# A hybrid decoder layer on eight cores: 16 projection tiles multiplied as plain fp32, and tile work placed on both sides of a step's own first work

## The chip, the cores and the metric

The kernel runs on the 8 cores of one Trainium2 chip. The metric is the time of the slowest core, in microseconds, median over runs. The cores share nothing while they run: each writes its own rows of the output.

## What is computed

One decoder layer over 1024 tokens and 16 meta tokens, of 1024 features, all in fp32:

```python
u = rmsnorm(h, norm_mix_g)
qa, ka, va, qr, kr, vr, gr_out, g_a, g_r = split(u @ w_in)      # w_in: 1024 x 11264
y_da = diff_attention(qa, ka, va, ...)       # 8 heads, two softmaxes each, ALiBi, then rms by head
y_ret = head_rms(retention(qr, kr, vr)) * silu(gr_out)          # 4 heads of 256 / 512, decay
merged = sigmoid(g_a) * (y_da @ w_proj_da) + sigmoid(g_r) * (y_ret @ w_proj_ret)
h = h + merged @ w_out
u = rmsnorm(h, norm_mlp_g)
h = h + square(relu(u @ w_up)) @ w_down      # 1024 -> 4096 -> 1024
out = rmsnorm(h, final_norm_g)[meta:]
```

In the names of the kernel `w_proj_da` is wd, `w_proj_ret` is wr, `w_out` is wo.

## The kernel before

**Work of a core.** A core owns 128 tokens, 16 of each block of 128, so that all cores have the same share of the causal work. It computes the keys of all tokens for the differential attention (steps `K`), its own queries (`qr`, `qa`), folds of the retention's queries into the key weights (`t`, `score`), the four gates of its tokens (`gate`, 32 tiles), the attention's logits and probabilities (`S`, `T`, one pair for each head), the retention applied to the tokens first and to the weights second (`retU`, `retV`), the same for the attention's values (`daU`, `daV`), the three projections (`wr`, `wd`, `wo`) and the MLP (`up`, `down`, four chunks of 1024 hidden features). `yrT`, `ydT`, `mT`, `uT` and `fT` are transposes on TensorE, whose results ScalarE and VectorE copy from PSUM.

**Precision.** TensorE multiplies fp32 data in one of two ways. Most products are made in three passes of fp32r (lines 674 to 676): each operand is split into a rounded part and its rest, `hi` and `lo`, and hi*hi, hi*lo and lo*hi are added. The weights arrive as tiles of 128 x 1024 (512 KB). For each, ScalarE writes the rounded part `w_hi` (line 1045, `high_part`), then VectorE writes the rest `w_lo` (line 662, `low_part`), and only then may TensorE start on the tile. For a tile that `is_plain` names (line 161), neither is made: TensorE multiplies the raw tile as fp32 (line 698). Each matmul of that kind shows as two records of 128 x 512 in the trace. Before, these are the eight tiles of daV and six of the first gate.

**What sets the order.** `make_plan` (line 80) writes out a list of 279 steps, PLAN, in TensorE's order; the end of each adds 1 to the semaphore `pe_step`. ScalarE and VectorE walk through the same list. At a step they may have *first work*, which depends on earlier steps (a split of probabilities `a_hi`, `a_lo`, listed in `A_SPLIT_AT`; the gates' functions at retU 3), and *own work*, which waits for the step's end and reads its result from PSUM. Between these stand the splits of the weight tiles and of the token tiles (`x_hi`, `x_lo`). Each engine works strictly in the order of its list, so where a split stands decides both when the tile is there and what waits behind it.

Where splits stand is decided when the program is built, by `place_tiles` (line 265), which simulates the two engines with the durations in `scalar_work`, `vector_work`, `SCALAR_FIRST` and `VECTOR_FIRST`, and with step begins `BEGIN` from `step_ns`. Class `Queue` (line 238) keeps the engine's own work; `put` (line 250) returns the step at which a tile stands. A tile placed at step i stands ahead of everything that the engine does at step i, its first work too.

**Loads.** SyncE starts the loads in one order, STREAM, that of first use. A tile goes to a cell of SBUF, and its load waits for the step behind which the cell is free. In the same queue stand five others, among them the residual `x_res` (`load_own`), which is issued ahead of the first tile whose cell comes free at or after the step "wd half" 0.

**Projections.** `wd` multiplies the transposed attention output `ydT`, `wo` the transposed merged branches `mT`. Both are copied from PSUM by ScalarE into `ydT_hi`, `mT_hi`, and VectorE makes `ydT_lo`, `mT_lo`. The last tiles are multiplied half by half ("wd half", "wd lead": lines around `last_tiles`), so that VectorE can work on the first half of the columns in the meantime.

**The end.** After the last half of `down`, VectorE adds to `h_own`, ScalarE sums its squares, and VectorE computes 1/rms in 13 operations of one column (an integer guess and three Newton steps), multiplies by it and by the gain, and SyncE stores the two halves.

## Time and profile before

| | us |
|---|---|
| median of 3 runs | 593.36 (589.92, 593.36, 605.26) |
| the profiled execution's own time | 590.05 |
| its span on the slowest core, 6 | 588.2 |
| spans of cores 0 to 7 | 580.5, 587.1, 586.9, 580.5, 583.5, 587.5, 588.2, 580.1 |
| TensorE busy in the span | 543.1 (92%) |
| TensorE weight loads | 453.1 (77%) |
| VectorE busy | 383.8 (65%) |
| ScalarE busy | 316.1 (54%) |
| bytes moved | 110.71 MB, mean 188 GB/s |

The stages on core 6, by the ends of steps: keys, queries, folds and gates of the first part, scores and first heads to 251.8; the last heads to 293.7; retention to 358.7; attention values with `wr` to 454.5; wd and wo to 487.7; MLP to 580.1; the end to 588.2. All times below are of this execution and this core, counted from the start of its span. The mean granted clock of TensorE over the span is between 0.967 and 0.982 of full speed on the eight cores.

### The profile page before, as it was taken

What the parts mean: (1) busy time and instruction counts of PE and PEld (TensorE: products, weight loads), DVE (VectorE), ACT (ScalarE), POOL (GpSimd) and SP (SyncE); (2) the same over time, 40 slices, a digit from 0 to 9 for tenths busy, and PEclk for the clock granted to TensorE, in tenths of its full rate; (3) what the DMA queues carried; (4) which work ended last, traced back from release to release, by engine and by line L of the source; (5) the groups of instructions that cost most, each with busy time, mean ns of one, the idle gap of its engine ahead of it and who ended that gap; (6) DMA issues with size and microseconds to landing.
All of it is one profiled execution on the core that took longest, in us unless ns stands there. A gap on an engine that the chain in (4) does not pass through costs nothing.

```text
span 588.2 us, 7094 instructions; the slowest of 8 cores (580.1 to 588.2 us)
## 1 busy us (share of the span) xinstructions
PE 543.1 (92%) x2716; PEld 453.1 (77%) x2716; DVE 383.8 (65%) x514; ACT 316.1 (54%) x412; POOL 0.2 (0%) x4
## 2 busy tenths in 40 slices
PE   1999899999999999989996999999999869999994
PEld 1987576998789779856785787888888657888883
DVE  3997572565467666769565575624426858999995
ACT  4875462614534653366678356314326647877771
POOL 0000000000000000000000000000000000000000
PEclk9999999999999899978897899999999989999998
DMA  7999655013130131496482435564329999999941
GB/s 223 328 337 327 234 158 162 1 42 138 37 108 21 53 107 47 126 293 180 170 286 72 163 132 183 201 221 160 122 74 304 320 337 313 328 345 328 320 192 37
DMA packets 30530, 110.71 MB, mean 188 GB/s; under 512 B 3520, under 2 KB 3776, under 8 KB 30368
## 3 DMA queue, kind: packets, MB, share of 16 engines
q1 hardware_dynamic: 30496, 110.25, 56.8%
q8 instruction: 22, 0.36, 0.2%
q14 instruction: 12, 0.10, 0.1%
HBM read 109.71 MB, written 0.52 MB: 187 GB/s over the span
## 4 chain that ended last, share of the span: by engine, by line
PE 75%; DVE 8%; DMA 8%; ACT 6%; issue 3%; SPq 0%; DVEq 0%; ACTq 0%
PE psum L674 21%; PE psum L675 20%; PE psum L676 20%; DMA x_res<-in_x_own 3%; PE psum L806 3%; DVE w_lo L662 3%; DMA w_raw<-in_w 3%; PE psum L805 3%; PE psum L714 2%; PE psum L908 2%; DMA xt_raw<-in_xt 2%; PE psum L698 1%; PE psum L812 1%; ACT w_hi L1045 1%; DVE xt_raw L1322 1%
## 5 line engine op out<-in xcount | busy, mean ns | idle before, releaser
L662 DVE TENSOR_TENSOR w_lo<-w_raw,w_hi 128x1024 fp32r<-128x1024 f32 x170 | 199.1, 1220 | 47.7 <-ACT w_hi L1045 47.1
L1045 ACT ACTIVATE w_hi<-w_raw 128x1024 fp32r<-128x1024 f32 x170 | 174.2, 1057 | 71.2 <-DMA w_raw<-in_w 42.0
L674 PE MATMUL psum<-xt_hi,w_hi 128*128 128x348 f32 x192 | 63.6, 331 | 12.1 <-DVE xt_lo L1311 12.1
L675 PE MATMUL psum<-xt_lo,w_hi 128*128 128x348 f32 x192 | 62.6, 326 | 0.0
L676 PE MATMUL psum<-xt_hi,w_lo 128*128 128x348 f32 x192 | 62.6, 326 | 0.0
L674 PEld LDWEIGHTS psum<-xt_hi,w_hi 128*128 128x128 f32 x192 | 36.9, 192 | 13.6 <-issue 13.0
L674 PE MATMUL psum<-w_hi,xo_hi 128*128 128x512 f32 x84 | 37.8, 451 | 2.0 <-DVE w_lo L662 2.0
L1110 ACT ACTIVATE z<-z,few 128x1044 f32<-128x1044 f32 x16 | 18.7, 1166 | 36.1 <-DVE few L1390 35.9
L1385 DVE CUSTOM_DVE_ANT_0 z<-psum,bias 128x1044 f32<-128x1044 f32 x16 | 19.9, 1245 | 27.1 <-PE psum L806 27.1
L675 PEld LDWEIGHTS psum<-xt_lo,w_hi 128*128 128x128 f32 x192 | 36.8, 192 | 0.0
L676 PEld LDWEIGHTS psum<-xt_hi,w_lo 128*128 128x128 f32 x192 | 36.8, 192 | 0.0
L676 PE MATMUL psum<-w_hi,xo_lo 128*128 128x512 f32 x84 | 35.6, 423 | 0.0
L675 PE MATMUL psum<-w_lo,xo_hi 128*128 128x512 f32 x84 | 35.5, 422 | 0.0
L674 PE MATMUL psum<-a_hi,x_hi 128*128 128x512 f32 (+2 forms) x88 | 31.7, 360 | 0.0
L675 PE MATMUL psum<-a_lo,x_hi 128*128 128x512 f32 (+2 forms) x88 | 31.1, 354 | 0.0
L676 PE MATMUL psum<-a_hi,x_lo 128*128 128x512 f32 (+2 forms) x88 | 31.1, 354 | 0.0
L1045 ACT ACTIVATE a_raw<-psum,few 128x96 f32<-128x96 f32 (+3 forms) x40 | 10.3, 350 | 31.8 <-PE psum L812 31.8
L674 PE MATMUL psum<-w_hi,uT_hi 128*128 128x512 f32 x64 | 25.4, 396 | 0.4 <-issue 0.4
L674 PE MATMUL psum<-w_hi,fT_hi 128*128 128x512 f32 x64 | 25.2, 394 | 0.0
L675 PE MATMUL psum<-w_lo,uT_hi 128*128 128x512 f32 x64 | 25.1, 392 | 0.0
L675 PE MATMUL psum<-w_lo,fT_hi 128*128 128x512 f32 x64 | 25.0, 391 | 0.0
L676 PE MATMUL psum<-w_hi,fT_lo 128*128 128x512 f32 x64 | 25.0, 391 | 0.0
...
## 6 DMA issues: line engine op xcount, KB each, us to landing
...
```

The costliest lines, as they stand in the source:

```text
L662: return engine.tensor_tensor(lo[:, :], raw[:, 0:lo.shape[-1]], hi[:, :].bitcast(F32), ALU.subtract)
L674: nc.tensor.matmul(out, st_hi, mv_hi, start=first, stop=False)
L675: nc.tensor.matmul(out, st_hi, mv_lo, start=False, stop=False)
L676: return nc.tensor.matmul(out, st_lo, mv_hi, start=False, stop=last)
L698: mm = nc.tensor.matmul(psum[:, OWN_BANKS[half], :], xo_gain[:, k, :], w_raw[tile][:, halves[half]], start=k == 0, stop=k == KT - 1)
L714: mm = nc.tensor.transpose(psum[:, bank, n * P:(n + 1) * P], src, ident[:, :])
L805: nc.tensor.matmul(out, q_hi[:, c, h, :], ks[h % 2][c][:, part], start=True, stop=False)
L806: mm = nc.tensor.matmul(out, q_lo[mine, h, :], ks[h % 2][c][mine, part], start=False, stop=True)
L908: mm = nc.tensor.matmul(psum[:, 4 + h // 4, (h % 4) * P:(h % 4 + 1) * P], pud[d % 2][:, h, :], w_raw[tile][:, h * P:(h + 1) * P], start=d ...
L1045: return nc.scalar.activation(dst, src, func, scale=scale)
L1110: nc.scalar.activation(z[:, c, 0:LQ], z[:, c, 0:LQ], ACT.Exp, bias=nb[:, c:c + 1], scale=DA_SCALE, accum_out=esum[:, c:c + 1]).then_inc(S[ ...
L1385: nc.vector.tensor_tensor_reduce(z[:, c, 0:LQ].rearrange("p (n k) -> p n k", n=3), psum[:, SCORE_BANKS[0]:SCORE_BANKS[0] + 3, 0:PART], bia ...
```

## The change

1. `is_plain` names wd and wo too: their 16 tiles are multiplied as fp32, with one transposed operand each, `ydT` and `mT`. Their `w_hi` and `w_lo` and the four operations for `ydT_lo` and `mT_lo` are gone.
2. `Queue` has two slots for a step, 2i and 2i + 1: a tile may stand ahead of the step's first work, or between the first work and the step's own. The loops of ScalarE and VectorE call `round_until` and `rests_until` at both places. In the order that results all tiles stand at the second.
3. On VectorE the rests of the next head's keys (`low_keys`) stand behind the first half of a head's logits, where they stood behind the second.
4. At retU 3 ScalarE computes only the silu of `gate_out`. The two sigmoids, and the load of the table for the root, stand at daU 3; VectorE waits for them at the last `wr`.
5. Two cells of SBUF open at other steps, two close at other steps, and `x_res` is issued behind ydT 1 in place of wd half 0.
6. The end: the root is taken on ScalarE, with a reciprocal and one Newton step on VectorE, the gain is multiplied in ahead, and the result is scaled and stored in two parts of 640 and 384 columns, the second by ScalarE and its own DMA queue.
7. Durations in the planner's tables follow these edits.

```diff
 def is_plain(tile):
-    return tile[0] == "daV" or tile[:2] == ("gate", 0) and tile[2] < 6
+    return tile[0] in ("daV", "wd", "wo") or tile[:2] == ("gate", 0) and tile[2] < 6
...
-        return {0: (0, 2000), 3: (0, 1250)}.get(s[2]) if s[1] >= 2 else None
+        return {0: (100, 2550), 3: (0, 1250)}.get(s[2]) if s[1] >= 2 else None
...
-                ("T", DA_HEADS - 1): 1050, ("retU", 3): 4500, ("qr", 4): 1250, ("score", 2): 2150, ("score", 4): 2150,
+                ("T", DA_HEADS - 1): 1050, ("retU", 3): 3200, ("daU", 3): 5000, ("qr", 4): 1250, ("score", 2): 2150, ("score", 4): 2150,
...
             if s in first:
-                self.own.append((BEGIN[i], first[s], i))
+                self.own.append((BEGIN[i], first[s], 2 * i))
             if work(s):
                 after, ns = work(s)
-                self.own.append((BEGIN[i + 1] + after, ns, i))
+                self.own.append((BEGIN[i + 1] + after, ns, 2 * i + 1))
...
-        under_way = int(np.searchsorted(BEGIN, start, side="right")) - 1
-        return start, max(min(under_way, step, most), self.last + 1, least)
+        under_way = 2 * int(np.searchsorted(BEGIN, start, side="right")) - 1
+        return start, max(min(under_way, slot, most), self.last + 1, least)
...
-        cells += [(w_at + 4 * PITCH, ("S", 6, 1), ("retU", 0), "k_lo", DA_HEADS),
-                  (hi_at, ("S", 6, 1), ("retU", 1), "k_lo", DA_HEADS),
+        cells += [(w_at + 4 * PITCH, ("gate", 2, 2), ("retU", 0), "kf", DA_HEADS),
+                  (hi_at, ("gate", 2, 3), ("retU", 1), "k_lo", DA_HEADS),
...
-            ("down", 2 * KT), ("uT", 0), ("uT", 0), ("wd half", 0), ("wr", 2 * KT - 1), ("mT", 0)))]
+            ("down", 2 * KT), ("uT", 0), ("uT", 0), ("ydT", 0), ("wr", 2 * KT - 1), ("mT", 0)))]
...
-                      (("wd half", 0), load_own), (("down", 2 * KT), load_gain)]
+                      (("ydT", 1), load_own), (("down", 2 * KT), load_gain)]
...
+            def plain_row(bank, st, tile, half, first, last):
+                pe.wait_ge(raw_in[sem_of[tile]], 16 * turn_of[tile])
+                return nc.tensor.matmul(psum[:, bank, :], st, w_raw[tile][:, halves[half]], start=first, stop=last)
...
             for i, step in enumerate(PLAN):
-                while tile and split_at[tile][0] == i:
-                    high_part(tile)
-                    tile = next(waiting, None)
+                round_until(2 * i)
...
                 if step == ("retU", 3):
-                    act.wait_ge(S["gate_out"], 8)
+                    copy(gate_out[:, :, :], gate_out[:, :, :], func=ACT.Silu).then_inc(S["sig"], 1)
+                if step == ("daU", 3):
                     for branch in (gate_a, gate_r):
-                        copy(branch[:, :], branch[:, :], func=ACT.Sigmoid)
-                    copy(gate_out[:, :, :], gate_out[:, :, :], func=ACT.Silu).then_inc(S["sig"], 1)
+                        copy(branch[:, :], branch[:, :], func=ACT.Sigmoid).then_inc(S["sig"], 1)
+
+                    copy(e_sd[:, 1:2], ones[:, 0:1], func=ACT.Sqrt)
                 if step in A_SPLIT_AT:
...
                         high_probs(a_hi, a_raw, j, slice(DA_AT[j], DA_AT[j + 1])).then_inc(S["a_hi"], 1)
+                round_until(2 * i + 1)
...
-                    if n[1] and 2 <= n[0] + 1 < DA_HEADS:
+                    if n[1] == 0 and 2 <= n[0] + 1 < DA_HEADS:
                         low_keys(n[0] + 1)
...
+                    dve.wait_ge(S["e_sd"], 1)
+                    link(nc.vector.reciprocal(e_rs[:, 0:1], e_sd[:, 0:1]))
+                    link(nc.vector.tensor_tensor(e_nt[:, 0:1], e_rs[:, 0:1], e_rs[:, 0:1], ALU.mult))
+                    link(nc.vector.scalar_tensor_tensor(e_nt[:, 0:1], e_nt[:, 0:1], -0.5, e_ms[:, 1:2], ALU.mult, ALU.mult))
+                    nc.vector.scalar_tensor_tensor(e_rs[:, 0:1], e_nt[:, 0:1], 1.5, e_rs[:, 0:1], ALU.add, ALU.mult)\
+                        .then_inc(S["e_rs"], 1)
+                    dve.wait_ge(S["e_rs"], 1)
+                    dve.wait_ge(S["o_gain"], 2)
+                    nc.vector.tensor_scalar(out_st[:, out_parts[0]], out_st[:, out_parts[0]], e_rs[:, 0:1], None,
+                                            ALU.mult).then_inc(S["fin"], 1)
```

ScalarE's list between the steps retU 1 and retU 2, before. Here `w_raw_121` and `122` are the tiles retV(1,0) and retV(1,1), 123 and 124 are retV(2,0) and retV(2,1), 125 and 126 retV(3,0) and retV(3,1); `pur_hi` is the own work of a retU step, and `a_hi` is first work:

```order
L1045 ACTIVATE a_hi<-a_raw 128x1024
L1045 ACTIVATE pur_hi_637<-psum,vecs 128x512
L1045 ACTIVATE w_hi_470<-w_raw_122 128x1024
L1045 ACTIVATE x_hi_596<-x_raw_597 128x896
L1045 ACTIVATE w_hi_471<-w_raw_123 128x1024
L1045 ACTIVATE w_hi_472<-w_raw_124 128x1024
L1045 ACTIVATE a_hi<-a_raw 128x896
L1045 ACTIVATE pur_hi_636<-psum,vecs 128x512
```

The same place in the changed kernel:

```order
L1064 ACTIVATE a_hi<-a_raw 128x1024
L1064 ACTIVATE w_hi_454<-w_raw_122 128x1024
L1064 ACTIVATE x_hi_564<-x_raw_565 128x896
L1064 ACTIVATE pur_hi_605<-psum,vecs 128x512
L1064 ACTIVATE w_hi_455<-w_raw_123 128x1024
L1064 ACTIVATE w_hi_456<-w_raw_124 128x1024
L1064 ACTIVATE a_hi<-a_raw 128x896
```

A `w_hi` and an `x_hi` have moved ahead of the `pur_hi`.

ScalarE's list at retU 3, before:

```order
L1045 ACTIVATE x_hi_606<-x_raw_607 128x896
L1045 ACT_TABLE_LOAD
L1045 ACTIVATE gate_a<-gate_a 128x1024
L1045 ACTIVATE gate_r<-gate_r 128x1024
L1045 ACT_TABLE_LOAD
L1045 ACTIVATE gate_out<-gate_out 128x2048
L1045 ACTIVATE a_hi<-a_raw 128x768
L1045 ACTIVATE pur_hi_637<-psum,vecs 128x512
```

and in the changed kernel:

```order
L1064 ACTIVATE w_hi_458<-w_raw_126 128x1024
L1064 ACTIVATE x_hi_574<-x_raw_575 128x896
L1064 ACT_TABLE_LOAD
L1064 ACTIVATE gate_out<-gate_out 128x2048
L1064 ACTIVATE a_hi<-a_raw 128x768
L1064 ACTIVATE pur_hi_605<-psum,vecs 128x512
```

One of the two table loads and the two operations on `gate_a` and `gate_r` are gone from there.

VectorE's list from the split of probabilities at retU 2 on, before (the two rows that follow it are the next `pur_lo` and `w_lo_304<-w_raw_126`):

```order
L1303 TENSOR_TENSOR a_lo<-a_raw,a_hi 128x896
L1311 SCALAR_TENSOR_TENSOR pur_lo_638<-psum,vecs,pur_hi_636 128x512
L662 TENSOR_TENSOR w_lo_299<-w_raw_121,w_hi_469 128x1024
L662 TENSOR_TENSOR w_lo_300<-w_raw_122,w_hi_470 128x1024
L662 TENSOR_TENSOR x_lo_598<-x_raw_597,x_hi_596 128x896
L1303 TENSOR_TENSOR a_lo<-a_raw,a_hi 128x768
L1311 SCALAR_TENSOR_TENSOR pur_lo_639<-psum,vecs,pur_hi_637 128x512
L662 TENSOR_TENSOR w_lo_301<-w_raw_123,w_hi_471 128x1024
L662 TENSOR_TENSOR w_lo_302<-w_raw_124,w_hi_472 128x1024
L662 TENSOR_TENSOR x_lo_603<-x_raw_602,x_hi_601 128x896
L662 TENSOR_TENSOR w_lo_303<-w_raw_125,w_hi_473 128x1024
L1303 TENSOR_TENSOR a_lo<-a_raw,a_hi 128x768
```

and in the changed kernel:

```order
L1337 TENSOR_TENSOR a_lo<-a_raw,a_hi 128x896
L666 TENSOR_TENSOR w_lo_299<-w_raw_121,w_hi_453 128x1024
L666 TENSOR_TENSOR w_lo_300<-w_raw_122,w_hi_454 128x1024
L666 TENSOR_TENSOR x_lo_566<-x_raw_565,x_hi_564 128x896
L1345 SCALAR_TENSOR_TENSOR pur_lo_606<-psum,vecs,pur_hi_604 128x512
L666 TENSOR_TENSOR w_lo_301<-w_raw_123,w_hi_455 128x1024
L1337 TENSOR_TENSOR a_lo<-a_raw,a_hi 128x768
L666 TENSOR_TENSOR w_lo_302<-w_raw_124,w_hi_456 128x1024
L666 TENSOR_TENSOR x_lo_571<-x_raw_570,x_hi_569 128x896
L666 TENSOR_TENSOR w_lo_303<-w_raw_125,w_hi_457 128x1024
L1345 SCALAR_TENSOR_TENSOR pur_lo_607<-psum,vecs,pur_hi_605 128x512
L666 TENSOR_TENSOR w_lo_304<-w_raw_126,w_hi_458 128x1024
```

The rests of tiles 121 and 122 stand ahead of the first `pur_lo`, that of tile 123 ahead of the next `a_lo`, and that of tile 126 one `pur_lo` earlier.

## Rows read from the trace of the kernel before

**Rows 1.** Windows, core 6, by stage: busy by engine, clock, DMA share, GB/s.
```profile
251.80:293.70 41.90, 38.26 (x127) 26.56 (x127) 30.64 (x46) 26.79 (x40) 0.00 (x0) 0.80 0.67 214
293.70:358.70 65.00, 57.43 (x290) 49.32 (x289) 39.88 (x44) 39.38 (x49) 0.00 (x0) 0.92 0.50 170
358.70:454.50 95.80, 95.34 (x544) 83.18 (x543) 43.87 (x68) 37.44 (x49) 0.00 (x0) 1.00 0.51 175
454.50:487.70 33.20, 25.98 (x108) 19.95 (x108) 22.07 (x27) 19.38 (x24) 0.00 (x0) 0.95 1.00 329
487.70:580.10 92.40, 92.03 (x420) 75.59 (x420) 83.56 (x88) 65.76 (x78) 0.00 (x0) 1.00 0.85 282
580.10:588.20 8.10, 0.00 (x0) 0.00 (x0) 4.22 (x16) 0.72 (x2) 0.00 (x0) 0.72 0.17 65
```

**Rows 2.** Timeline of PE, score step: start, us, engine, line, op, tiles.
```profile
192.34 0.40 PE L805 MATMUL psum<-ks,q_hi 128*128 128x348 f32 x1 [0.80 <-issue]
```

**Rows 3.** Timeline of PE in the retention: its three waits, in brackets.
```profile
310.73 0.76 PE L674 MATMUL psum<-w_hi,pur_hi 128*128 128x512 f32 x1 [2.85 <-DVE w_lo L662]
...
322.36 0.76 PE L674 MATMUL psum<-w_hi,pur_hi 128*128 128x512 f32 x1 [3.35 <-DVE w_lo L662]
...
334.34 0.50 PE L674 MATMUL psum<-w_hi,pur_hi 128*128 128x512 f32 x1 [1.37 <-DVE w_lo L662]
```

**Rows 4.** Timeline of ACT in the retention.
```profile
303.71 2.00 ACT L1045 ACTIVATE w_hi<-w_raw 128x1024 fp32r<-128x1024 f32 x2
305.60 0.94 ACT L1045 ACTIVATE a_hi<-a_raw 128x896 fp32r<-128x896 f32 x1
...
312.19 1.28 ACT L1045 ACT_TABLE_LOAD   x1
313.48 1.06 ACT L1045 ACTIVATE gate_a<-gate_a 128x1024 f32<-128x1024 f32 x1
...
315.49 1.28 ACT L1045 ACT_TABLE_LOAD   x1
316.79 1.91 ACT L1045 ACTIVATE gate_out<-gate_out 128x2048 f32<-128x2048 f32 x1
318.61 0.82 ACT L1045 ACTIVATE a_hi<-a_raw 128x768 fp32r<-128x768 f32 x1
```

**Rows 5.** Timeline of DVE in the retention.
```profile
306.58 1.09 DVE L1303 TENSOR_TENSOR a_lo<-a_raw,a_hi 128x896 fp32r<-128x896 f32 x1 [2.42 <-ACT a_hi L1045]
...
309.37 2.35 DVE L662 TENSOR_TENSOR w_lo<-w_raw,w_hi 128x1024 fp32r<-128x1024 f32 x2
...
319.46 0.96 DVE L1303 TENSOR_TENSOR a_lo<-a_raw,a_hi 128x768 fp32r<-128x768 f32 x1 [6.74 <-ACT a_hi L1045]
...
321.00 2.35 DVE L662 TENSOR_TENSOR w_lo<-w_raw,w_hi 128x1024 fp32r<-128x1024 f32 x2
```

**Rows 6.** Timeline of PE: plain fp32 rows, and fp32r rows in the MLP.
```profile
67.44 3.67 PE L698 MATMUL psum<-w_raw,xo_gain 128*128 128x512 f32 x8 [0.78 <-ACT rbc L1045]
...
575.78 0.40 PE L674 MATMUL psum<-w_hi,fT_hi 128*128 128x512 f32 x1
...
579.71 0.39 PE L676 MATMUL psum<-w_hi,fT_lo 128*128 128x512 f32 x1
```

**Rows 7.** PE's waits in the projections (timeline), and the chain's transfer (start, us).
```profile
468.86 0.50 PE L674 MATMUL psum<-w_hi,mT_hi 128*128 128x512 f32 x1 [2.33 <-DVE mT_lo L1303]
...
474.73 0.69 PE L714 MATMUL psum<-ident,merged 128*128 128x128 f32 x2 [2.85 <-DVE merged L1511]
...
465.52 18.53 DMA x_res<-in_x_own
```

**Rows 8.** Timeline of the tail.
```profile
580.14 0.75 DVE L1549 SCALAR_TENSOR_TENSOR h_own<-psum,few,h_own 128x512 f32<-128x512 f32 x1 [1.32 <-PE psum L676]
581.80 0.16 DVE L1555 TENSOR_TENSOR few<-few 128x1 f32<-128x1 f32 x1 [0.92 <-ACT junk L1213]
...
584.31 1.41 DVE L1559 SCALAR_TENSOR_TENSOR out_st<-h_own,few,g_fin 128x512 f32<-128x512 f32 x2
```

More of the change, by code:

```diff
@@ L373 @@
     "fT_lo": "their rest is there", "o_sum": "half of the last sum is there", "o_sum_sq": "ScalarE summed its squares",
-    "fin": "half of the result is there", "out": "half of the result is stored",
+    "o_gain": "VectorE put the last gain on half of the sum", "e_rs": "the last 1 / rms is there",
+    "e_part": "half of the mean square is there", "e_sd": "ScalarE took the root of the whole",
+    "fin": "VectorE's part of the result is there", "fin_act": "ScalarE's part of the result is there", "out": "half of the result is stored",
 }
@@ L1582, in _ @@
                 if k == 0:
[L1583 to L1584 removed]
+                    low_part(dve, nc.vector, waiting.pop(0)).then_inc(S["w_lo"], 1)
                 if k >= 3:
@@ L1594, in _ @@
             for i, step in enumerate(PLAN):
-                while tile and low_at[tile][0] == i:
-                    low_part(dve, nc.vector, tile).then_inc(S["w_lo"], 1)
-                    tile = next(waiting, None)
+                rests_until(2 * i)
                 if step in (("score", 3), ("score", 5)):
```

175 lines of the change are left out of this document (94 added, 81 removed).

## The prediction, as it was recorded before the changed kernel ran

> **What bounds the kernel now.** I read the windows by stage first, then TensorE's timeline in the stages where its busy time falls short of the stage, then the rows of ScalarE and VectorE just before each wait. The stages [rows 1] differ. From 358.7 to 454.5 TensorE is busy for 95.34 of 95.80 us at full clock, and from 487.7 to 580.1 for 92.03 of 92.40: there only fewer or shorter matmuls help. Three stages are not like that. In the retention, 293.7 to 358.7, it is busy for 57.43 of 65.00 us, at a mean granted clock of 0.92. In the projections, 454.5 to 487.7, it is busy for 25.98 of 33.20, with the DMA engines at share 1.00 and 329 GB/s. In the tail, 580.1 to 588.2, it does nothing. The reader should see that ScalarE (39.38 of 65.00) and VectorE (39.88) are far from full in the retention, so what TensorE waits for there is the order of their work, not its amount.
>
> The three waits of the retention all end with a `w_lo` [rows 3]: 2.85, 3.35 and 1.37 us, 7.57 together, and that is the 65.00 - 57.43. The clock costs on top (1 - 0.92) x 65.00 = 5.2 us at most, and the first matmul behind each long wait takes 0.76, where the same form takes 0.40 at full clock [rows 3, 6].
>
> **The change, part by part.** The span is 588.2 and the profiled execution's own time 590.05, so 1.85 us lie around the span. I sum against 590.05; the median of the runs, 593.36, is 0.6% above it and the lowest run 589.92, so I count the profiled one as an ordinary run.
>
> *Retention.* Two waits come from in-order queues. ScalarE rounds `a_hi` (128x896) at 305.60, behind two `w_hi` that began at 303.71 [rows 4], and VectorE idles 2.42 us for it [rows 5]; then come `pur_lo` at 308.70, which needs a `pur_hi` that ScalarE can only write after the step retU 2 ended (about 307.9), and only then the `w_lo` at 309.37 for which TensorE waits until 310.73. In the changed order the two tiles' rests stand ahead of `pur_lo`, and on ScalarE one `w_hi` and `x_hi` have moved ahead of `pur_hi`, at a time when ScalarE is waiting for TensorE. One `w_hi` and one `x_hi` are about 1.9 (two `w_hi` take 2.00), so `a_hi` begins some 1.7 us earlier (303.9), `a_lo` ends at about 305.8, and the first `w_lo` ends 1.2 later, at 307.0, before TensorE wants it at 307.9 (310.73 - 2.85). The 2.85 goes.
>
> The second: `a_hi` (128x768) starts at 318.61, behind table load (1.28), two sigmoids (from 313.48), a second table load (1.28) and the silu (1.91) [rows 4]; `a_lo` therefore starts at 319.46 after 6.74 idle us [rows 5], and the next `w_lo` at 321.00. Afterwards one table load and the silu stand there. From the end of a `pur_hi` of 0.6 that starts at 307.9: `w_hi` and `x_hi` 1.9, load 1.28, silu 1.85, `a_hi` 0.8, so it ends at 314.3 where it ended at 319.4. The `w_lo` of retV(2,0) stands ahead of `a_lo` now and is ready by 310.5; that of retV(2,1) stands behind it: 314.3 + 0.95 + 1.15 = 316.4. TensorE took 8.3 us for two tiles and retU 3, from 310.73 to 322.36 - 3.35 = 319.0 [rows 3]; at full rate from the start I take 1.5 off (the tiles' first half dozen matmuls, each 0.2 to 0.3 dearer), so from 307.9 it is there at 314.7 and, one tile of 1.4 later, asks at 316.1. So 0.3 of the 3.35 stays, 0.6 with the hand-over. The third (1.37, before retV(3,1)) ends with a `w_lo` that stands behind the `pur_lo` which follows retU 4, the step just done; in the changed order it stands behind that of retU 3: gone. Waits from 7.6 to 0.6 are -7.0. As TensorE no longer idles, the half-rate stretches behind the idle times should go too, all but the one carried in from the attention's end (its clock is 0.80 [rows 1]); of 5.2 I leave 1.7: -3.5. Together **-10.5**. Bounds: -6 (one wait stays, or the clock gives nothing back) to -12.5 (all waits and all clock).
>
> The two sigmoids, with two table loads, now stand at the step daU 3. That is 2 x 1.28 + 2 x 1.0 = 4.6 us in a stage in which ScalarE is busy for 37.44 of 95.80 us [rows 1], and their result is wanted at wr 15, its last step. I cost them at nothing; without cover it would be 4.6.
>
> The row shows the load from 312.19 to 313.47 and the sigmoid at 313.48: nothing lies between [rows 4]. The Trainium skill, "ScalarE: Activation LUTs", section "What ACT_TABLE_LOAD costs", puts a drain of about 1.38 us on top of the 1.283 us of the load. By that rule the silu and `a_hi` would come 1.4 us later, and the retention would save 9.1 in place of 10.5; I go by the row.
>
> *Attention.* At 192.34 a score step waits 0.80 with VectorE behind on `kf` [rows 2]; a `w_lo` stands ahead of it now, and the rests of the next head's keys are made one step sooner. With a little of the clock behind it **-1.0**, bounds 0 and -2.6. In 251.8 to 293.7 (38.26 of 41.90 busy, clock 0.80) nothing in the new order shortens what TensorE waits for: 0, bounds -2 and +2.
>
> *Projections.* A tile in fp32r is six matmuls of 0.231 (17 intervals from 575.78 to 579.71 are 3.93, so 1.39 a tile) [rows 6]. In plain fp32 eight records take 3.67 in all; with one record's 0.6 or so taken as overlapping end, they are spaced 0.43, four to a tile: 1.72. So 0.33 more for each of 16 tiles, +5.2 of TensorE, while 16 `w_hi` of 1.0, 16 `w_lo` of 1.15 and four rests of 0.7 go. But the stage ends with a transfer: `x_res` lands at 465.52 + 18.53 = 484.05 [rows 7], and h, the transposes and the MLP wait for it. Ahead of it in the queue, counted from the step that frees their places (daU 7, in the full stage), are 24 tiles of 512 KB, before and after: wd 4 to 7, wo, up 0, up 1 to 3 before; wd 7, wo, up 0, up 1 to 6 after. At 329 GB/s a tile is 1.59 us, and 24 of them 38 us either way. TensorE idles 33.20 - 25.98 = 7.2 us in the stage, 2.33 of it for `mT_lo`, 2.85 for `merged`; +5.2 fits into that. What follows `x_res` is three half tiles of the last wo step, 6 records of 0.43 in place of 9 of 0.231: +0.5. On ScalarE the two `mT` copies now stand behind splits of up tiles, which wait for their landing; 0.2 for that. **+0.7**, bounds -1 (`x_res` a little sooner) and +5.2 (nothing hidden).
>
> *MLP.* TensorE-bound: 64 tiles x 6 x 0.231 = 88.7 of 92.4; DMA share 0.85. **0**, bounds -1 and +1.
>
> *Tail.* Before: h at 580.14, the square, 13 small VectorE operations from 581.80 to 584.31 (0.193 each), and two output operations of 0.7 [rows 8]. After: one root on ScalarE and five small VectorE operations, of which four follow the root; then one multiply of 640 columns beside ScalarE's 384. From 581.7: root 0.3, hand-over 0.1, four small ones 0.8, hand-over and a multiply 0.7, in place of 2.5 and 1.4: **-2.4** with the first output's transfer starting no later, bounds -1.3 (a dearer reciprocal and root) and -3.
>
> Sum: -10.5 - 1.0 + 0.7 + 0 - 2.4 = -13.2; 590.05 - 13.2 = **576.9**.
>
> **The rivals.** (A) *Retention gives only half*: behind the waits removed, VectorE is next late with another `w_lo`, or the clock stays low because a shorter idle time keeps it so. For it speaks that the planner's own durations decide the order and that the first half of the stage starts at a low clock [rows 1]; against, that both engines have 25 idle us in the stage. Retention -5: 582.4. (B) *Plain tiles are not hidden*: if `x_res` lands earlier than I count, or the `mT` copies wait for landings, the +5.2 shows: 576.9 + 4.5 = 581.4. Against: DMA share 1.00. (C) *The attention's end is shortened too*, by an order that moves ScalarE's `a_hi` and splits: half of its idle and clock loss (3.6 + 0.2 x 41.9 = 12, of which 4): 573. (D) *The clock falls in the MLP*, the other side: the projections' waits, at the same place just before it, grow until TensorE enters the MLP as it leaves the attention, at 0.80 [rows 1]. Then 92.4 x (1/0.8 - 1) = +23: 600. It decides from a mean clock of the MLP below 0.87 (+13). Against: the waits of 2.33 and 2.85 are there before, and the clock of the MLP is 1.00. The Trainium skill, "TensorE: Matmul & The Clock Gate", section "HAM oscillation", describes matmuls that fall to half rate again and again between waits for transfers; in this trace the stage of the projections, the one most bound by transfers, has 0.95.
>
> **How the numbers follow.** Forecast 0.60, A 0.12, B 0.11, C 0.12, D 0.05. About 2% (11.8 us) is what a measurement of this kernel can tell from no change; 2% below 590.05 is 578.2. Of the forecast's 0.60 I put 0.45 under that, since its bounds (retention -6 to -12.5, tail -1.3 to -3) straddle it; with C that is 0.57 faster. Within 2%: 0.15 + A + B + 0.03 of D = 0.41. Slower: 0.02. The range 570 to 587 holds the forecast's bounds and A, B, C, and leaves D out and the far ends of the others, about 0.2.
>
> **What would show it.** Retention: a window of some 55 us with TensorE busy for 54 and a clock near 0.97; no wait over 1 us with a `w_lo` behind it, one ACT_TABLE_LOAD ahead of the silu. If it is still above 60, A. Projections: `x_res` landing about 30 us after the stage's start, still the last to come; if TensorE has no wait there and the stage is 37 us or more, B. MLP: 92 us at 1.00; a clock under 0.87 is D. Tail: about 5.7 us. The prediction fails most easily where a wait that I call gone is only moved to the next tile.

## The result, and the profile after

| | before | after |
|---|---|---|
| median | 591.93 us (4 runs) | 582.81 us (4 runs, 582.45 to 584.07) |
| the profiled execution | 590.05 | 582.70 |
| its span, core 6 | 588.2 | 580.9 |
| spans of cores 0 to 7 | see above | 571.6, 579.1, 571.9, 578.4, 570.5, 577.0, 580.9, 575.1 |

The ratio to before is 0.986, 95% interval 0.982 to 0.990: some 8 us less, where 13.2 were forecast. The forecast leaned, with a chance of 0.57, to a gain of more than 2%; the measured one is 1.4%. The windows of the kernel after, core 6, cut at the same steps as [rows 1], with one window more, since the time moved where the prediction had put nothing. The columns are those of [rows 1]:

```profile
0.00:208.80 208.80, 193.62 (x1013) 164.79 (x1014) 133.10 (x186) 106.93 (x142) 0.20 (x4) 1.00 0.49 153
208.80:259.00 50.20, 45.64 (x213) 38.07 (x211) 26.26 (x42) 19.58 (x31) 0.00 (x0) 0.86 0.31 87
259.00:299.70 40.70, 35.33 (x137) 24.87 (x136) 30.55 (x46) 27.08 (x41) 0.00 (x0) 0.92 0.70 226
299.70:353.20 53.50, 52.79 (x289) 46.51 (x288) 39.77 (x44) 37.26 (x47) 0.00 (x0) 1.00 0.64 208
353.20:448.30 95.10, 95.10 (x545) 83.47 (x544) 36.98 (x61) 32.20 (x44) 0.00 (x0) 1.00 0.59 188
448.30:481.80 33.50, 30.95 (x77) 13.39 (x75) 22.87 (x25) 19.35 (x23) 0.00 (x0) 0.95 0.98 343
481.80:574.40 92.60, 91.91 (x420) 75.69 (x420) 71.55 (x78) 59.69 (x72) 0.00 (x0) 1.00 0.78 262
574.40:580.90 6.50, 0.00 (x0) 0.00 (x0) 2.80 (x8) 1.63 (x4) 0.00 (x0) 0.66 0.21 81
```

The kernel before, core 6, cut at the same steps there (its first window ends at 211.20):

```profile
211.20:250.80 39.60, 39.60 (x213) 33.57 (x211) 26.45 (x42) 18.66 (x31) 0.00 (x0) 1.00 0.38 109
250.80:293.70 42.90, 39.26 (x137) 27.56 (x135) 30.67 (x46) 27.72 (x41) 0.00 (x0) 0.80 0.67 216
```

The second window, from the end of step K(5,3) to that of K(7,3), holds the heads 4 and 5 of the attention. It took 39.60 us without any wait and takes 50.20: 4.56 idle (50.20 - 45.64) and 6.0 more of busy time at a mean clock of 0.86. Everything else is shorter or within 0.3 us:

| from the end of | before | after | difference | forecast |
|---|---|---|---|---|
| start to K(5,3) | 211.2 | 208.8 | -2.4 | -1.0 |
| K(5,3) to K(7,3) | 39.6 | 50.2 | **+10.6** | 0 |
| K(7,3) to T7 (end of the attention) | 42.9 | 40.7 | -2.2 | 0 |
| retention | 65.0 | 53.5 | -11.5 | -10.5 |
| attention values, wr | 95.8 | 95.1 | -0.7 | 0 |
| projections | 33.2 | 33.5 | +0.3 | +0.7 |
| MLP | 92.4 | 92.6 | +0.2 | 0 |
| end | 8.1 | 6.5 | -1.6 | -2.4 |
| sum | 588.2 | 580.9 | -7.3 | -13.2 |

The table is of the slowest core, and core 6 is the dearest case of this window: cores 0 to 5 went from 39.6 to between 45.1 and 45.4, core 7 to 47.8, core 6 to 50.2; the mean of the eight is 46.1, 6.5 more. (The means of the other stages moved like the table: retention 64.4 to 53.6, projections 31.8 to 32.1.) Two waits stand there in TensorE's timeline of the kernel after, core 0, one in each head; the third row is core 6:

```profile
216.06 0.43 PE L817 MATMUL psum<-ks,q_hi 128*128 128x348 f32 x1 [1.76 <-DVE few L1419]
...
237.87 0.42 PE L817 MATMUL psum<-ks,q_hi 128*128 128x348 f32 x1 [1.78 <-DVE few L1419]
```
```profile
216.72 0.42 PE L817 MATMUL psum<-ks,q_hi 128*128 128x348 f32 x1 [1.75 <-DVE few L1419]
```

On core 6 the wait of the next head is 2.81. The clock makes the rest of the difference. Behind each of these two waits core 6 has a stretch of 6.8 us at 0.50, the lower of the clock's two levels (1.2 GHz); on core 0 there is one such stretch, of 3.4 us, behind the second wait. Core 6, then core 0:

```profile
218.10:224.90 6.80, 6.80 (x22) 6.17 (x22) 5.23 (x11) 4.41 (x8) 0.00 (x0) 0.50 0.00 0
```
```profile
239.90:243.40 3.50, 3.50 (x13) 3.41 (x13) 2.05 (x5) 1.71 (x4) 0.00 (x0) 0.51 0.00 0
```

TensorE wants to start the second half of the scores, S(4,1), and waits for VectorE to have read the first half (the logits, line 1419). Why VectorE is late, its timeline and ScalarE's on core 6 show:

```profile
214.28 1.22 DVE L666 TENSOR_TENSOR w_lo<-w_raw,w_hi 128x1024 fp32r<-128x1024 f32 x1 [3.52 <-ACT w_hi L1064]
215.42 1.24 DVE L1419 CUSTOM_DVE_ANT_0 z<-psum,bias 128x1044 f32<-128x1044 f32 x1
...
216.88 2.50 DVE L1337 TENSOR_TENSOR ks<-kf,ks 64x1044 fp32r<-64x1044 f32 x2
219.41 1.25 DVE L1419 CUSTOM_DVE_ANT_0 z<-psum,bias 128x1044 f32<-128x1044 f32 x1
```
```profile
211.02 2.14 ACT L1064 ACTIVATE ks<-kf 64x1044 fp32r<-64x1044 f32 x2
213.18 1.06 ACT L1064 ACTIVATE w_hi<-w_raw 128x1024 fp32r<-128x1024 f32 x1
```

TensorE made the scores' first half from 211.17 to 213.4, but a `w_lo` stands ahead of the logits and waits 3.52 us for its `w_hi`. It is the rest of the key tile K6 (and K7, one head later). The planner put it there: with the key rests (`low_keys`, 2.50 us) planned behind the first half of the logits, it reckoned that the tile would be late behind them, and placed it a step earlier than before: its list has the rest of K6 at S(4,1) before and at S(4,0) after, that of K7 at S(5,1) and at S(5,0).

The rows that answer to [rows 3], [rows 4] and [rows 5], retention, core 6: TensorE's only wait, ScalarE's one table load, and VectorE's rest of retV(2,0) ahead of `a_lo`. (Not all tiles stand at the second of a step's two places, as was said above: the planner's list has VectorE's rests of retV(0,0) and retV(0,1) at the first of retU 1. The tiles of the three waits do stand at the second.)

```profile
322.45 0.50 PE L678 MATMUL psum<-w_hi,pur_hi 128*128 128x512 f32 x1 [0.71 <-DVE w_lo L666]
```
```profile
315.36 0.94 ACT L1064 ACTIVATE x_hi<-x_raw 128x896 fp32r<-128x896 f32 x1
316.32 1.28 ACT L1064 ACT_TABLE_LOAD   x1
317.62 1.91 ACT L1064 ACTIVATE gate_out<-gate_out 128x2048 f32<-128x2048 f32 x1
319.44 0.83 ACT L1064 ACTIVATE a_hi<-a_raw 128x768 fp32r<-128x768 f32 x1
```
```profile
315.66 1.22 DVE L666 TENSOR_TENSOR w_lo<-w_raw,w_hi 128x1024 fp32r<-128x1024 f32 x1
320.30 0.96 DVE L1337 TENSOR_TENSOR a_lo<-a_raw,a_hi 128x768 fp32r<-128x768 f32 x1 [3.42 <-ACT a_hi L1064]
321.17 1.22 DVE L666 TENSOR_TENSOR w_lo<-w_raw,w_hi 128x1024 fp32r<-128x1024 f32 x1
```

The moved functions at daU 3 (ScalarE), TensorE's wait in the projections, and what the chain holds there, as [rows 7]:

```profile
378.69 1.28 ACT L1064 ACT_TABLE_LOAD   x1
379.99 1.06 ACT L1064 ACTIVATE gate_a<-gate_a 128x1024 f32<-128x1024 f32 x1
```
```profile
462.73 0.66 PE L726 MATMUL psum<-ident,merged 128*128 128x128 f32 x4 [2.38 <-DVE merged L1541]
```
```profile
458.94 18.75 DMA x_res<-in_x_own
```

The end, which answers to [rows 8]:

```profile
576.02 0.29 ACT L1238 ACTIVATE few<-few 128x1 f32<-128x1 f32 x1
576.41 0.16 DVE L1592 RECIPROCAL few<-few 128x1 f32<-128x1 f32 x1 [0.24 <-ACT few L1238]
...
577.20 0.55 DVE L1599 TENSOR_SCALAR out_st<-out_st,few 128x640 f32<-128x640 f32 x1
577.26 0.62 ACT L1064 ACTIVATE out_st<-out_st,few 128x384 f32<-128x384 f32 x1 [0.94 <-DVE few L1595]
577.78 0.35 SPq L654 DMA_DIRECT2D out<-out_st  x1
```

The experiments below ran on three chips where in most executions some or all cores were granted a clock of 0.81 for about 160 of their first 230 us, the kernel before included, and whole times are 15 to 19 us longer for it.

### The profile page after: what moved, and what is told of

Same layout as the page of the kernel before. It is cut to its first block, busy times and chain, and to the rows that moved or that the text cites. A ratio compares the mean times of both kernels' runs of the same rounds, so it can differ in the third digit from the quotient of the medians.

```text
span 580.9 us, 6976 instructions; the slowest of 8 cores (570.5 to 580.9 us)
## 1 busy us (share of the span) xinstructions
PE 545.3 (94%) x2684; PEld 446.8 (77%) x2684; DVE 363.9 (63%) x488; ACT 303.7 (52%) x400; POOL 0.2 (0%) x4
## 4 chain that ended last, share of the span: by engine, by line
PE 80%; DMA 7%; DVE 6%; ACT 4%; issue 2%; SPq 0%; ACTq 0%; DVEq 0%
PE psum L678 22%; PE psum L679 21%; PE psum L680 21%; DMA x_res<-in_x_own 3%; PE psum L920 2%; PE psum L818 2%; PE psum L817 2%; PE psum L709 2%; PE psum L726 2%; DVE w_lo L666 2%; DMA w_raw<-in_w 2%; DMA xt_raw<-in_xt 2%; PE psum L702 1%; DVE z L1419 1%; ACT w_hi L1064 1%
## 5 line engine op out<-in xcount | busy, mean ns | idle before, releaser
L666 DVE TENSOR_TENSOR w_lo<-w_raw,w_hi 128x1024 fp32r<-128x1024 f32 x154 | 182.8, 1221 | 62.8 <-ACT w_hi L1064 62.1
L1064 ACT ACTIVATE w_hi<-w_raw 128x1024 fp32r<-128x1024 f32 x154 | 158.9, 1057 | 76.4 <-DMA w_raw<-in_w 60.7
L678 PE MATMUL psum<-xt_hi,w_hi 128*128 128x348 f32 x192 | 66.2, 345 | 11.3 <-DVE xt_lo L1345 11.3
L679 PE MATMUL psum<-xt_lo,w_hi 128*128 128x348 f32 x192 | 65.0, 338 | 0.0
L680 PE MATMUL psum<-xt_hi,w_lo 128*128 128x348 f32 x192 | 64.8, 337 | 0.0
L678 PEld LDWEIGHTS psum<-xt_hi,w_hi 128*128 128x128 f32 x192 | 38.9, 203 | 13.0 <-issue 12.1
L679 PEld LDWEIGHTS psum<-xt_lo,w_hi 128*128 128x128 f32 x192 | 38.9, 203 | 0.0
L679 PE MATMUL psum<-a_lo,x_hi 128*128 128x512 f32 (+2 forms) x88 | 31.1, 354 | 0.0
L680 PE MATMUL psum<-a_hi,x_lo 128*128 128x512 f32 (+2 forms) x88 | 31.1, 354 | 0.0
L817 PE MATMUL psum<-ks,q_hi 128*128 128x348 f32 x48 | 21.0, 437 | 7.9 <-DVE few L1419 6.9
L1064 ACT ACTIVATE pud<-psum,vecs 128x512 f32<-128x512 f32 x8 | 5.5, 689 | 40.1 <-PE psum L842 40.1
L680 PE MATMUL psum<-w_hi,uT_lo 128*128 128x512 f32 x64 | 25.1, 391 | 0.0
```

The lines of the kernel that those rows point to most:

```text
L666: return engine.tensor_tensor(lo[:, :], raw[:, 0:lo.shape[-1]], hi[:, :].bitcast(F32), ALU.subtract)
L678: nc.tensor.matmul(out, st_hi, mv_hi, start=first, stop=False)
L679: nc.tensor.matmul(out, st_hi, mv_lo, start=False, stop=False)
L680: return nc.tensor.matmul(out, st_lo, mv_hi, start=False, stop=last)
L817: nc.tensor.matmul(out, q_hi[:, c, h, :], ks[h % 2][c][:, part], start=True, stop=False)
L1064: return nc.scalar.activation(dst, src, func, scale=scale)
```

## The experiments

I compare stages, each between the ends of the same two steps, in stretches that lie behind that lower clock. Where a ratio is given, it is to the kernel before on the same chip, with its 95% interval; a whole time in us is that of a single execution in which no core had the clock of 0.81, and runs that had none have no whole time here.

**after_k67: the rests of K6 and K7 behind the logits.**

```diff
         raw_cell, hi_cell, behind, hi_behind, first, split_at, low_at = place_tiles(cells)
+        for h in (4, 5):
+            low_at["K", h + 2] = 2 * STEP["S", h, 1] + 1, low_at["K", h + 2][1]
```

> The changed kernel, but VectorE makes the rests of the key tiles K6 and K7 behind the first half of the logits of heads 4 and 5 (and behind the next head's key rests), not ahead of them. Theory (these two w_lo, which wait for a ScalarE operation that ends at 213.6 on core 0, hold the logits up, and TensorE waits 1.8 us for them in S(4,1) and S(5,1), with half-rate stretches behind): K(5,3) to K(7,3) takes 39.6 to 41 us in place of 45.1 on core 0 and 50.2 on core 6; the whole is 5 to 6 us under the changed kernel, about 577.3, ratio to before 0.976. Rival (the key rests themselves, which now stand between the two halves of the logits, are the hold-up): those stay where they are, so K(5,3) to K(7,3) stays at 45 and the whole at about 582.8.

The theory fell: the window K(5,3) to K(7,3) took 45.1 to 46.7 us over the eight cores (mean 45.9, where the changed kernel's is 46.1), and 46.7 on cores 0 and 1, where it was 45.1. The rival's 45 is near, but the wait is not where it was. The logits now start at once, but the `w_lo` has gone behind the key rests, and the wait has moved from S(4,1) to the first matmul with that tile, K(6,0). VectorE's and then TensorE's timeline, core 1:

```profile
212.49 1.25 DVE L1421 CUSTOM_DVE_ANT_0 z<-psum,bias 128x1044 f32<-128x1044 f32 x1 [2.64 <-PE psum L820]
...
213.96 2.50 DVE L1339 TENSOR_TENSOR ks<-kf,ks 64x1044 fp32r<-64x1044 f32 x2
216.49 1.23 DVE L668 TENSOR_TENSOR w_lo<-w_raw,w_hi 128x1024 fp32r<-128x1024 f32 x1
```
```profile
217.97 0.40 PE L680 MATMUL psum<-xt_hi,w_hi 128*128 128x348 f32 x1 [1.98 <-DVE w_lo L668]
```

So the tile's place ahead of the logits is not the whole cause: behind the 2.5 us of key rests it comes late as well.

**after_oldkeys: the key rests behind the second half again.**

```diff
-        return 0, 4050 if s[2] == 0 and 2 <= s[1] + 1 < DA_HEADS else 1550
+        return 0, 4000 if s[2] and 2 <= s[1] + 1 < DA_HEADS else 1550
...
-                    if n[1] == 0 and 2 <= n[0] + 1 < DA_HEADS:
+                    if n[1] and 2 <= n[0] + 1 < DA_HEADS:
```

> The changed kernel with the next head's key rests back behind the second half of the logits (code and the planner's durations for it); the planner then places the rests of K6 and K7 as before, and a few rests of the retention otherwise. Both theories on the attention expect K(5,3) to K(7,3) at about 39.6 us, and the whole at about 577 to 578, ratio 0.976. If the retention of 53.5 us depends on the order that the planner then gives up, it is longer by 1 to 3 us and the whole is about 580.

The loss is gone: 39.6 us on every core, no idle. The execution without the lower clock took 578.34 us, 4.5 under the changed kernel's 582.81. The retention gives back 3.0 (56.5 against 53.5), with a wait of 2.18 at retV(2,0): the planner now puts the rest of that tile behind the `a_lo` of retU 3, where the changed kernel has it ahead. Core 1:

```profile
209.20:248.80 39.60, 39.60 (x212) 33.57 (x211) 26.34 (x43) 19.84 (x32) 0.00 (x0) 1.00 0.44 113
...
288.60:345.10 56.50, 54.32 (x289) 47.70 (x288) 40.17 (x44) 37.65 (x47) 0.00 (x0) 0.97 0.59 198
```

**after_fix2: the rest of K6 (K7) between the logits and the key rests.** The lines of after_k67, and:

```diff
                     logits(*n)
+                    if n in ([4, 0], [5, 0]):
+                        rests_until(2 * STEP["S", n[0], 1] + 1)
```

> The changed kernel, but VectorE makes the rest of K6 (K7) between the first half of the logits of head 4 (5) and the next head's key rests. Theory after the last run (it takes both: ahead of the logits this w_lo holds S(4,1) up, behind the 2.5 us of key rests it holds K(6,0) up): the two heads K(5,3) to K(7,3) take 19.8 us each as before, in place of 21.8 to 25.4; the whole is 4 to 7 us under the changed kernel, about 577.5. Rival (the 2.5 us of key rests between the two halves are late for something in any order): a new wait of 1 us or more in each head, 581 or more.

Held for the window: 39.6 us on every core. The retention took 53.5 on core 0 and 53.5 to 55.5 over the cores (53.5 to 54.0 in the changed kernel). The ratio to before is 0.978 (0.974 to 0.982), where the changed kernel's was 0.986 (0.982 to 0.990): 4 to 5 us less by the middle values, though the two intervals touch.

```profile
209.30:248.90 39.60, 39.60 (x212) 33.57 (x211) 26.24 (x42) 19.14 (x31) 0.00 (x0) 1.00 0.35 112
...
291.90:345.40 53.50, 52.93 (x289) 46.50 (x288) 39.70 (x44) 37.39 (x47) 0.00 (x0) 1.00 0.62 207
```

The three runs settle where the loss came from: the edit that moves the key rests. It works in two ways, by the place that it makes the planner choose for K6 and K7, and by the 2.5 us themselves. The key rests may stand between the two halves of the logits, and cost nothing there, as long as the tile's rest stands behind the first half and ahead of them.

**before_gates: the sigmoids alone moved to daU 3**, in the kernel before.

```diff
                 if step == ("retU", 3):
                     act.wait_ge(S["gate_out"], 8)
+                    copy(gate_out[:, :, :], gate_out[:, :, :], func=ACT.Silu).then_inc(S["sig"], 1)
+                if step == ("daU", 3):
                     for branch in (gate_a, gate_r):
-                        copy(branch[:, :], branch[:, :], func=ACT.Sigmoid)
-                    copy(gate_out[:, :, :], gate_out[:, :, :], func=ACT.Silu).then_inc(S["sig"], 1)
+                        copy(branch[:, :], branch[:, :], func=ACT.Sigmoid).then_inc(S["sig"], 1)
```

> The kernel before with the two sigmoids alone moved from retU 3 to daU 3, order of everything else unchanged. Theory: a_hi (128x768) starts 3.3 us sooner, VectorE's w_lo for retV(2,0) ends near 318.1 and TensorE's wait of 3.35 us before it goes with its half-rate stretch: retention 60 us in place of 65.0, the whole 5 us under before, ratio 0.9915. Rival (slots alone carry the gain): retention 65, ratio 1.000. Nothing else moves; daU 3's stage stays 95.8.

My theory fell: the retention took 61.9 to 65.0 us over the cores, mean 64.1 (62.5 to 65.1, mean 64.4, before), ratio 1.008 (1.002 to 1.014). The wait of 3.35 only shrank to 2.86. The silu did come 3.3 us sooner, but the `w_lo` of retV(2,0) stands behind `pur_lo`, which needs a `pur_hi` that ScalarE may write only when TensorE has ended retU 3, the step right before the tile is wanted. Core 4, VectorE, then TensorE:

```profile
312.11 0.96 DVE L1304 TENSOR_TENSOR a_lo<-a_raw,a_hi 128x768 fp32r<-128x768 f32 x1 [3.43 <-ACT a_hi L1045]
317.13 0.75 DVE L1312 SCALAR_TENSOR_TENSOR pur_lo<-psum,vecs,pur_hi 128x512 fp32r<-128x512 f32 x1 [4.07 <-ACT pur_hi L1045]
317.80 2.35 DVE L662 TENSOR_TENSOR w_lo<-w_raw,w_hi 128x1024 fp32r<-128x1024 f32 x2
```
```profile
319.16 0.47 PE L674 MATMUL psum<-w_hi,pur_hi 128*128 128x512 f32 x1 [2.86 <-DVE w_lo L662]
```

**before_slots: the planner's two slots alone**, in the kernel before.

```diff
-                self.own.append((BEGIN[i], first[s], i))
+                self.own.append((BEGIN[i], first[s], 2 * i))
...
-                self.own.append((BEGIN[i + 1] + after, ns, i))
+                self.own.append((BEGIN[i + 1] + after, ns, 2 * i + 1))
```

> The kernel before with the planner's two slots alone. Theory: the wait of 2.85 before retV(1,0) and that of 1.37 before retV(3,1) go, but a_hi (128x768) still stands behind two table loads and three functions, and the w_lo for retV(2,0) stands behind a_lo: TensorE comes 4 us sooner to retV(2,0) and waits there until about 321.5, so the wait grows to 6 or 7 us: retention 62.7 in place of 65.0. With the wait at S(3,0) gone (-1 to -2.4) the whole is 3 to 5 us under before, ratio 0.993. Rival (the slots carry all): retention 54, ratio 0.979.

The waits at retV(1,0) and retV(3,1) went and the one at retV(2,.) grew to 5.48 us; the retention took 59.8 to 61.3, mean 60.2, so 4.1 less than the mean before, where I had reckoned 2.3; the clock came back too (0.94 for 0.92). Heads 4 and 5 stayed at 39.6, and the start to K(5,3) took 208.1 to 209.8 us on the six cores without the lower clock (208.8 to 213.2 before); the wait of 0.80 at S(3,0), which every core shows before, is gone on all eight, and that is the slots' work. The execution without the lower clock took 586.29 us.

```profile
314.31 0.77 PE L674 MATMUL psum<-w_hi,pur_hi 128*128 128x512 f32 x1 [5.48 <-DVE w_lo L662]
```

**after_gates3: the sigmoids back at retU 3**, in the changed kernel.

```diff
                 if step == ("retU", 3):
+                    for branch in (gate_a, gate_r):
+                        copy(branch[:, :], branch[:, :], func=ACT.Sigmoid).then_inc(S["sig"], 1)
                     copy(gate_out[:, :, :], gate_out[:, :, :], func=ACT.Silu).then_inc(S["sig"], 1)
                 if step == ("daU", 3):
-                    for branch in (gate_a, gate_r):
-                        copy(branch[:, :], branch[:, :], func=ACT.Sigmoid).then_inc(S["sig"], 1)
```

> The changed kernel with the two sigmoids back at retU 3, behind the first table load and ahead of a second. Theory (slots and gates are worth more together than apart: the slots took 4.8 us from the retention, the gates alone nothing): the retention takes 60 us again in place of 53.5, with one wait of 5 to 6 us before a tile of retV(2,.), and the whole is 6.5 us longer, about 589.3. Rival (once the slots are there the gates' place is hidden): retention 54 to 55, whole 583 to 584.

The theory held, with less than it reckoned: the retention took 58.3 to 58.5 us on every core, 4.8 more in the mean, with a wait of 4.02; the execution without the lower clock 589.67 us. With the two runs before it this makes a square, in means over the cores: neither 64.4, gates alone 64.1, slots alone 60.2, both 53.6. The gates' move is worth 0.3 us without the slots and 4.8 with them, inside the changed kernel (58.4 and 53.6). That slots alone make 60.2 there and 58.4 here is the work of the other edits, which no run takes apart.

```profile
326.29 0.50 PE L678 MATMUL psum<-w_hi,pur_hi 128*128 128x512 f32 x1 [4.02 <-DVE w_lo L666]
```

**after_oldtail: the old end**, its code put back on VectorE, ScalarE and SyncE.

```diff
-            sp.wait_ge(S["fin"], 1)
-            sp.dma_start(t["out"][:, out_parts[0]], out_st[:, out_parts[0]]).then_inc(S["out"], 16)
+            for half in range(2):
+                sp.wait_ge(S["fin"], half + 1)
+                sp.dma_start(t["out"][:, halves[half]], out_st[:, halves[half]]).then_inc(S["out"], 16)
```

> The changed kernel with the old end (13 small VectorE operations, two halves, one queue). Theory: the end takes 8.1 us again in place of 6.5, and the whole is 1.6 us longer, about 584.4; nothing else moves. Rival (part of the gain comes from elsewhere, such as the table of the root loaded at daU 3): the stages before move too, by more than 0.3 us.

The end took 8.1 us on every core against 6.5, and the stages before did not move beyond what differs between cores (the retention 53.6 in the mean, as in the changed kernel; the window of heads 4 and 5 45.1 to 50.0, there 45.1 to 50.2). The edit is worth 1.6 us.

**after_split: wd and wo in three passes again.**

```diff
-    return tile[0] in ("daV", "wd", "wo") or tile[:2] == ("gate", 0) and tile[2] < 6
+    return tile[0] == "daV" or tile[:2] == ("gate", 0) and tile[2] < 6
...
-                      (("ydT", 1), load_own), (("down", 2 * KT), load_gain)]
+                      (("wd half", 0), load_own), (("down", 2 * KT), load_gain)]
```

> The changed kernel with wd and wo split again into high part and rest, transposed operands too, and x_res issued behind wd half 0 as before. Theory (the plain tiles' extra 5.2 us of TensorE lies beside the queue that ends with x_res): wr 15 to wo half 1 takes 30 to 33.5 us as in the changed kernel, the MLP 92.5, the whole 582.8 within 1 us. Rival (plain tiles cost time that x_res does not cover): the stage is 3 to 5 us shorter and the whole about 578.5.

Held, but for three cores that took 0.3 to 0.7 us more than was expected: the projections took 30.0 to 34.2 us (mean over the eight cores 32.7; the changed kernel 30.4 to 33.9, mean 32.1), the MLP 91.7 to 92.4, and the execution without the lower clock 583.05 us. In the row of core 2 TensorE is busy for 26.64 us, where in the changed kernel it is busy for 29.3 on that core and for 30.95 on core 6 above, and the stage is no shorter:

```profile
446.20:480.40 34.20, 26.64 (x110) 20.86 (x109) 21.64 (x27) 19.21 (x24) 0.00 (x0) 0.92 1.01 335
```

So the plain tiles cost nothing and, here, gave nothing: one for one they trade VectorE's and ScalarE's time, of which neither is short, for TensorE's idle time.

**fix2_xearly and split_xearly: x_res issued earlier**, with plain and with split tiles.

```diff
-                while others and behind[tile] >= STEP[others[0][0]]:
+                while others and (behind[tile] >= STEP[others[0][0]] or tile == ("up", 1, 1) and len(others) == 2):
```

> The changed kernel with the rests of K6 and K7 placed as in the run before, and x_res issued six tiles earlier in the queue, so that it lands some 9 us sooner. Theory (x_res ends the projections' stage and covers the plain tiles; without it TensorE's own 31 us come next): wr 15 to wo half 1 takes 30 to 32 us on every core in place of 30.4 to 33.9, the whole 1 to 2 us less. Rival (what holds the stage is the merged copy behind a split that waits for a landing): 33 to 34 still on the late cores.

> As the run with x_res earlier, but wd and wo split into high part and rest again (x_res then lands some 15 us sooner). If the plain tiles' 5.2 us were hidden only by x_res, the stage is shorter with split tiles than with plain ones once x_res is early: 27 to 29 us against 30 to 32, unless VectorE's 20 further us of rests are late. Rival (splits of the up tiles and landings hold both): no difference, 30 to 34 us.

With plain tiles the rival held: `x_res` lands 17 to 21 us after wr 15 in place of 26 to 30, and the stage still takes 31.1 to 34.3 (mean 33.0). What holds h then is another transfer of the same queue: in the chain of waits of core 1 a tile of up lands at 486.3, its `w_hi` and `w_lo` follow, and `h_own` stands behind that `w_lo` on VectorE. With split tiles the stage takes 27.1 to 31.9 (mean 30.2), 2.8 less. The price of the plain tiles is real once the cover is thinner. The two windows, plain and split, core 1:

```profile
458.30:492.60 34.30, 31.00 (x77) 13.15 (x76) 23.68 (x27) 20.23 (x24) 0.00 (x0) 0.95 0.95 327
```
```profile
456.70:486.90 30.20, 26.64 (x109) 20.35 (x107) 21.38 (x26) 18.70 (x22) 0.00 (x0) 0.89 1.01 336
```

The ratio of fix2_xearly to before is 0.978 (0.973 to 0.983), no better than after_fix2.

**fix2_attn and best_split: the end of the attention reordered.** A list of tiles is placed by hand, and the key rests of head 7 are made later (fix2_attn: behind T6; best_split, which also has the split tiles and the early `x_res`: behind the combination of head 6). The lines of best_split; those of fix2_attn place gate(3,0) at T6:

```diff
+        for where, step, tiles in ((split_at, ("S", 6, 0), (("gate", 2, 4), ("gate", 2, 5))),
+                                   (low_at, ("S", 6, 1), (("gate", 2, 4), ("gate", 2, 5))),
+                                   (low_at, ("gate", 2, 4), (("gate", 2, 6), ("gate", 2, 7), ("gate", 3, 0))),
...
-                    if n[1] == 0 and 2 <= n[0] + 1 < DA_HEADS:
+                    if n[1] == 0 and 2 <= n[0] + 1 < DA_HEADS - 1:
```

> The changed kernel with the rests of K6 and K7 placed as in the run before (behind the logits, ahead of the key rests), and the end of the attention reordered in the same manner: ScalarE splits two gate tiles behind its copies of probabilities, VectorE makes the logits of heads 6 and 7 ahead of the gate tiles' rests that are not yet wanted, and the key rests of head 7 behind T6. Theory (what is left of the attention's waits is again what stands ahead of an urgent operation in VectorE's list): K(7,3) to T7 takes 35 to 38 us in place of 38.6 to 43, the whole is 3 to 5 us under that run. Rival (VectorE is simply full there): 38.5 or more, nothing gained.

> wd and wo split again, x_res early, the rests of K6 and K7 as in the runs before, and the end of the attention reordered once more, now with the key rests of head 7 right behind the combination of head 6 (in the earlier try they came after T6, and a w_hi whose cell they free waited 7.3 us for them). Theory: K(7,3) to T7 takes 35 to 38 us in place of 38.6 to 43, with no wait of 7 us at gate(3,1); projections 27 to 32; the whole 3 us under the run with split tiles and early x_res. Rival (VectorE is full there): K(7,3) to T7 still 39 to 42, no gain over that run.

Neither gained anything in that window. They took 40.5 to 45.5 us and 39.9 to 44.8, in the mean 42.7 and 42.1, where the changed kernel's mean is 40.2. The wait at S(7,1) that they were to take away went, and one of 7.46 us came in its place, 5.53 in the second, ahead of gate(3,0). The row names a `w_lo`, but that of gate(3,0) was there at 280.47. What TensorE also waits for is the PSUM of the third gate, which ScalarE copies out at 286.50 (`gate_a`). That copy stands behind the `w_hi` of gate(3,1) in ScalarE's list; this `w_hi` goes to a cell of SBUF that the key rests of head 7 free, and ScalarE stood idle for 7.31 us for them. They end at 281.17 + 2.49 = 283.66. Core 1 of fix2_attn, TensorE, ScalarE, VectorE:

```profile
287.31 0.77 PE L690 MATMUL psum<-w_hi,xo_hi 128*128 128x512 f32 x1 [7.46 <-DVE w_lo L678]
```
```profile
283.75 2.00 ACT L1076 ACTIVATE w_hi<-w_raw 128x1024 fp32r<-128x1024 f32 x2 [7.31 <-issue]
...
286.50 1.25 ACT L1076 ACTIVATE gate_a<-psum,few 128x512 f32<-128x512 f32 x2
```
```profile
281.17 2.49 DVE L1349 TENSOR_TENSOR ks<-kf,ks 64x1044 fp32r<-64x1044 f32 x2
```

So VectorE's list was not the only limit: memory was the next. Whether the window could be shorter with VectorE as busy as it is, no run shows. best_split still has the lowest ratio to the kernel before, 0.977 (0.975 to 0.979), by its projections (28.6 to 32.3 us) and the mended heads 4 and 5; after_fix2's 0.978 (0.974 to 0.982) can't be told from it. fix2_attn alone came to 0.985 (0.980 to 0.989). On the six cores without the lower clock, in two executions, best_split took 563.3 to 572.7 us, where the cores of the changed kernel take 570.5 to 582.3.

## Why the prediction was right, and where it was not

The median, 582.81, lies in the range and the sign is right; the size is about two thirds of the forecast. That it lies in the range is in part luck: one stage cost 10.6 us that nothing in the working allowed for, and four others came out better than forecast by 1.4, 2.2, 1.0 and 0.7 us. Without these 5.3 us the median would be about 588, above the range's 587.

- *Retention, -10.5.* Right in its mechanism and nearly in size: -11.5. The wait foreseen at 0.6 us is there with 0.71, at the tile foreseen, retV(2,1), and the other two are gone: -6.9, where -7.0 was forecast. I had left 1.7 us for the clock; it is 1.00 over the whole stage, so TensorE's busy time fell by 4.6 in place of 3.5. What the working did not say, and before_gates shows, is that the parts are not additive: it laid the second wait to the sigmoids, but moved alone they gave 0.3 us.
- *Attention, "the rests of the next head's keys are made one step sooner", costed at nothing.* This is the step that failed. The operations were counted as moved, not what stands behind them: 2.5 us of key rests put ahead of the second half of the logits changed the planner's place for K6 and K7, and the first half of the logits came to stand behind a `w_lo` that waited 3.5 us for its `w_hi`. It cost +5.5 us on core 0, 2.0 of them slower matmuls behind the waits, and +10.6 on core 6, 6.0 of them. My bounds of 0 and -2.6 for the whole stretch had no positive end, though the stage before was at 39.60 of 39.60 busy and could only lose. The wait at S(3,0), the -1.0, was worth -2.4: 0.80 for the wait, and a stretch of 3.4 us at a clock of 0.50 behind it (194.5 to 197.9, before), which costs 1.7 and was counted as 0.2.
- *Attention's end, 0 with bounds of -2 and +2.* -2.2, with a clock of 0.92 in place of 0.80 (-1.5 in the mean of the cores). This is the direction of rival C. No run takes this gain apart; with the slots alone the window did not shorten (mean 41.7, as before).
- *Gates at daU 3 at nothing.* Right: the stage took 95.10 of 95.10 busy.
- *Table load.* Between the load's end (316.32 + 1.28 = 317.60) and the silu at 317.62 lies nothing, as in [rows 4]; the same at 378.69 and 379.99. By the Trainium skill, "ScalarE: Activation LUTs", section "What ACT_TABLE_LOAD costs", there would be a drain of some 1.4 us there; the rows decide against it here.
- *Projections, +0.7.* +0.3, and after_split shows the cover to be real. But I named `x_res` as what ends the stage, and with it early the stage was as long: the whole queue of tiles holds it. `x_res` landed 29.4 us after wr 15, as foreseen.
- *MLP, 0.* +0.2 at clock 1.00; rival D did not come.
- *End, -2.4.* -1.6, the term that was mis-sized. From the last matmul to the first store's issue it was 4.99 us (580.10 to 585.09) and is 3.38 (574.40 to 577.78). The new end took what was foreseen: from the root to the first store's issue 1.76 us (576.02 to 577.78), forecast 1.9. The old end was overrated: I had counted both of its output operations (1.4), but only the first stood ahead of the first store, so it was 3.29 from 581.80 and not 3.9. And the terms as written, 3.9 less 1.9, make -2.0 and not -2.4.

Rivals A and B are out: the retention gave all, and the plain tiles were hidden. The plain tiles, which the change is named for, gave nothing either (after_split). The moves of cells were not run alone.
